# Index products with the expert's columns stationary and places in the item's own body, in a mixture-of-experts encoder on one Trainium2 core

## The chip, the cores and the metric

One core of a Trainium2 chip runs the whole program; the other seven do nothing. The core has TensorE (PE, products into PSUM), VectorE (DVE), ScalarE (ACT), GpSimd (POOL) and SyncE (SP), which only starts DMAs here, and 16 DMA engines. The metric is the device time of one execution in microseconds, as the median of several runs.

## What is computed

One encoder layer over 1024 tokens of width 1024: attention and pooling, then a mixture of 32 experts, top 4 each, exact, in f32. The part that matters here:

```python
    logits = (hf @ w_router + b_router).astype(jnp.float32)
    topv, topi = lax.top_k(logits, TOP_K)           # TOP_K = 4 of N_EXPERTS = 32
    gates = jax.nn.softmax(topv, axis=-1)
    ...
    def expert_block(args):
        e, tok, gt = args
        xb = hf[tok]
        g = xb @ w_gate[e] + b_gate[e]
        u = xb @ w_up[e] + b_up[e]
        g = jnp.minimum(g, SWIGLU_LIMIT)
        u = jnp.clip(u, -SWIGLU_LIMIT, SWIGLU_LIMIT)
        act = (u + 1.0) * (g * jax.nn.sigmoid(g * SWIGLU_ALPHA))
        y = act @ w_down[e] + b_down[e]
        return y * gt[:, None].astype(y.dtype)
    ...
    out = jnp.zeros((N, D), h.dtype).at[row_tok].add(y.reshape(P, D).astype(h.dtype))
```

## The kernel before

Attention, output projection and router take the first 540 us. Then an item is one expert with up to 128 of its tokens (slots). There are as many items as the data asks for, at least 32; the count and the tables of items (which expert, how many tokens, which layout) are made on the chip and read into registers. Each engine runs the item loop by itself, j being the item's number, and they meet only at semaphores. TensorE has four bodies, for 32, 64, 96 and 128 tokens, and branches to one of them (`run_item`); the other engines have one body for all. With fewer tokens the array is split by columns: a product with 64 or 32 stationary columns uses a half or a quarter of it, and the halves or quarters work on different columns of the expert's weights. So the rows of a result lie in PSUM by a layout that depends on the kind of item (three `KINDS`).

To know which tokens an item has, `compare` on VectorE makes a 0/1 matrix (`picks`, tokens by slots, eight blocks of 128 tokens, bf16) and `index` on TensorE multiplies it with six columns per token (`parts_e`: three whose sum is the token's number plus one, three whose sum is its gate). The stationary side is the picks block (128 columns), the moving side the six columns; out comes slots by six in bank 6 (line 1465). `index_parts` copies that to `idxb`. Out of it come two things:
- the row numbers (`row_numbers`, lines 1092 to 1095), by which POOL gathers the item's token rows with an indirect DMA (line 598), two items ahead; TensorE transposes them in two halves into bank 7 (`row_transposes`, line 1473), ScalarE moves them to `xT` (line 807);
- the places and gates in the item's own layout: `spread_index` multiplies `idxb` by 0/1 matrices, eight small products for all three kinds at once (line 1487), and `places` on VectorE (lines 1108 to 1115) takes those of the item's kind. They are made an item ahead (`later`), kept in `nextitem`, copied to `dest` and `dgate` near the end of VectorE's body, and used by ScalarE's scaled copy of the result (line 856) and POOL's scatter-add (line 642).

The order in a body of TensorE: waits; spread of item j+1; bias products (1540, 1547); first halves of gate and up (1554, 1566); `rows(0)`; index of item j+2; second halves, the hidden transposes (1574, `hidden`), `rows(1)`, bias of down (1583 to 1592), down (1604, 1615, 1627, 1639). VectorE per unit b of 256 columns: clamp and product (`unit`, 1184 to 1189), after ScalarE's sigmoid (825). ScalarE also chooses the next expert's bias rows (`choose`, 811), on which the next body waits (`s_chosen`). SP loads the weights of the next expert as soon as TensorE has released a quarter; its queue is only these loads in the stage of the items.

## Time and profile before

| | |
|---|---|
| time, median of 3 runs | 2234.3 us (2232.83 to 2234.88) |
| profiled execution, first to last instruction (span) | 2233.1 us |
| TensorE busy | 2168.6 us (97%) |
| VectorE busy | 645.9 us (29%) |
| ScalarE busy | 613.1 us (27%) |
| GpSimd busy | 460.4 us (21%) |
| HBM traffic | 504.73 MB, 226 GB/s |
| spread products (1487), busy | 30.8 us, 384 products |
| index products (1465), busy | 18.7 us, 392 of 6 columns |

The profile gives no time around the span of its execution; the span is 1.2 us under the median of the timed runs. Busy times of products overlap, since each is a pipeline: where the text speaks of what a group costs, it takes the distance between starts in the timeline. The largest waits of TensorE are in the first 560 us and in a few items of 32 tokens.

### The profile page before, as it was taken

How to read it: one execution, taken by the hardware profiler on the slowest of the kernel's cores; microseconds unless marked ns; L12 is line 12 of the kernel's file. 1: busy time of each engine (PE TensorE's matmuls, PEld its weight loads, DVE VectorE, ACT ScalarE, POOL GpSimd, SP SyncE). 2: the span in 40 equal slices, each digit the busy share in tenths (PEclk: the TensorE clock that was granted, in tenths of full speed). 3: DMA queues.
4: the chain of work that ended last, by engine and by line, in shares of the span. 5: the costliest groups of instructions: out<-in, count | busy, mean ns of one | idle time of the engine just before them, and what ended most of it. 6: DMA issues, size and time to landing. Idle time of an engine off the chain costs nothing.

```text
span 2233.1 us, 30784 instructions
## 1 busy us (share of the span) xinstructions
PE 2168.6 (97%) x10323; PEld 1007.6 (45%) x10324; DVE 645.9 (29%) x1868; ACT 613.1 (27%) x1208; POOL 460.4 (21%) x491
## 2 busy tenths in 40 slices
PE   8999999996999999999999899999999999999996
PEld 4444577543444344344434434434443444444443
DVE  2100599255322223121122212212112221222223
ACT  2000588311222322222223222322123221322223
POOL 1014011223121212212121221221122112122222
PEclk9999999997999999999999999999999999999998
DMA  7100300335568967858869795793889968677775
GB/s 265 44 36 0 116 1 1 103 122 207 201 202 296 361 223 245 303 172 325 304 214 363 229 371 190 246 363 112 328 314 373 359 225 283 252 254 263 258 263 187
DMA packets 150889, 501.08 MB, mean 224 GB/s; under 512 B 10570, under 2 KB 35935, under 8 KB 150303
## 3 DMA queue, kind: packets, MB, share of 16 engines
q1 hardware_dynamic: 115184, 445.20, 51.9%
q0 software_dynamic: 33792, 50.35, 11.0%
q10 hardware_dynamic: 1874, 5.02, 0.6%
q8 instruction: 24, 0.39, 0.1%
q14 instruction: 15, 0.11, 0.0%
HBM read 461.64 MB, written 43.09 MB: 226 GB/s over the span
## 4 chain that ended last, share of the span: by engine, by line
PE 93%; DMA 3%; DVE 2%; issue 1%; ACT 1%; POOL 0%; DVEq 0%; ACTq 0%; SPq 0%; POOLq 0%
PE psum L1566 41%; PE psum L1604 15%; PE psum L1294 10%; PE psum L1355 5%; PE psum L1615 4%; PE psum L1378 3%; PE psum L1344 3%; PE psum L1473 2%; DMA weights<-in_w_down 2%; PE psum L1574 2%; PE psum L1554 1%; PE psum L1627 1%; PE psum L1639 1%; PE psum L1387 1%; DMA weights<-in_w_up 1%
## 5 line engine op out<-in xcount | busy, mean ns | idle before, releaser
L1566 PE MATMUL psum<-weights,work 128*128 128x512 f32 (+2 forms) x3008 | 950.4, 595 | 0.0
L1566 PEld LDWEIGHTS psum<-weights,work 128*128 128x128 f32 (+2 forms) x3008 | 365.8, 159 | 487.6 <-issue 487.2
L642 POOL DMA_INDIRECT residual_rows<-work x184 | 287.6, 1563 | 457.2 <-ACT work L856 410.7
L1604 PE MATMUL psum<-weights,work 128*128 128x512 f32 x768 | 340.0, 595 | 0.0
L598 POOL DMA_INDIRECT work<-normed_rows,work x48 | 49.4, 1030 | 839.9 <-DVE work L1095 778.9
L1294 PE MATMUL psum<-weights 128*128 128x512 f32 x512 | 220.9, 593 | 1.3 <-DVE weights L928 1.3
L1604 PEld LDWEIGHTS psum<-weights,work 128*128 128x128 f32 x768 | 142.1, 190 | 166.2 <-issue 166.2
L1184 DVE TENSOR_SCALAR work<-psum 128x256 f32<-128x256 f32 x188 | 79.7, 424 | 417.8 <-ACT work L825 415.0
L825 ACT ACTIVATE work<-psum 128x256 f32<-128x256 f32 x188 | 71.9, 383 | 379.6 <-PE psum L1566 359.6
L807 ACT ACTIVATE work<-psum 128x512 f32<-128x512 f32 x96 | 57.6, 600 | 426.6 <-PE psum L1473 426.6
L1294 PEld LDWEIGHTS psum<-weights 128*128 128x128 f32 x512 | 96.8, 190 | 122.0 <-issue 120.4
L856 ACT ACTIVATE work<-psum,work 128x256 f32<-128x256 f32 x184 | 72.0, 474 | 278.7 <-PE psum L1604 205.7
L1102 DVE CAST work<-psum 128x6 bf16<-128x6 f32 x47 | 7.7, 165 | 458.1 <-PE psum L1465 456.3
L1355 PE MATMUL psum<-weights 128*128 128x512 f32 x256 | 112.7, 594 | 0.0
L829 ACT ACTIVATE work<-psum 128x256 f32<-128x256 f32 x188 | 72.4, 385 | 144.4 <-PE psum L1574 144.3
L1615 PE MATMUL psum<-weights,work 128*64 128x512 f32 x480 | 109.6, 598 | 0.0
L1108 DVE TENSOR_REDUCE work<-psum 128x8 f32 x47 | 8.7, 184 | 312.4 <-PE psum L1487 305.3
L1189 DVE SCALAR_TENSOR_TENSOR work<-work 128x256 f32<-128x256 f32 x188 | 80.1, 426 | 19.5
L970 DVE CUSTOM_DVE_ANT_0 work<-psum,weights 128x1024 f32<-128x1024 f32 x64 | 78.4, 1225 | 11.6 <-PE psum L1344 11.5
L722 ACT ACTIVATE work<-work,negmax 128x1024 f32<-128x1024 f32 x64 | 73.3, 1145 | 22.3 <-DVE negmax L974 22.3
L1186 DVE TENSOR_TENSOR work<-psum,work 128x256 f32<-128x256 f32 x188 | 77.9, 415 | 0.0
L1574 PEld LDWEIGHTS psum<-ident,work 128*128 128x128 f32 x284 | 36.9, 140 | 89.8 <-issue 85.0
(214 smaller groups left out, 1708.5 us busy)
## 6 DMA issues: line engine op xcount, KB each, us to landing
weights<-in_w_gate SPq DMA_DIRECT2D x64, 2048.0 KB
weights<-in_w_up SPq DMA_DIRECT2D x64, 2048.0 KB
weights<-in_w_down SPq DMA_DIRECT2D x64, 2048.0 KB, 10.4
weights<-in_w_in SPq DMA_DIRECT2D x8, 768.0 KB, 14.2
residual_rows<-x SPq DMA_DIRECT2D x9, 512.0 KB, 3.8
normed_rows<-work ACTq DMA_DIRECT2D x9, 512.0 KB, 3.9
x<-in_x SPq DMA_DIRECT2D x8, 512.0 KB, 9.6
bias_rows_repeated<-bias_rows SPq DMA_DIRECT2D x4, 1024.0 KB, 10.1
```

Of the source, the lines that this page charges most:

```text
L642: pl.indirect_dma_start(acc_d[:, :], bass.IndirectOffsetOnAxis(dest[:, b:b + 1], 0), yrow[:, b * BLK:(b + 1) * BLK], None, compute_op=ALU. ...
L722: act.activation(pr, pr, ACT.Exp, bias=negmax[:, c:c + 1], accum_out=expsum[:, c:c + 1]).then_inc(s_ex, 1)
L970: dve.tensor_tensor_reduce(out=prob[:, set_of(u), m, :], in0=PS[:, 2 * m * HALF:(2 * m + 2) * HALF], in1=bias[:, h, at:at + SEQ], scale=1. ...
L1184: dve.tensor_scalar(ucl[:, b, :], bank(b, BLK, BLK), LIMIT + 1.0, 1.0 - LIMIT, ALU.min, ALU.max).then_inc(s_ucl, 1)
L1186: dve.tensor_tensor(gact[:, b, :], bank(b, BLK), sig[:, b, :], ALU.mult).then_inc(s_sg, 1)
L1189: dve.scalar_tensor_tensor(hid[:, b, :], gact[:, b, :], ACT_LIMIT, ucl[:, b, :], ALU.min, ALU.mult).then_inc(s_hid, 1)
L1294: return pe.matmul(bank(4 + n % 4), lhs, rhs, start=(k == 0), stop=(k == DT - 1))
L1355: mm = pe.matmul(bank(n % 4), mixT[:, c, i * P:(i + 1) * P], w_out[:, c, q * HALF:(q + 1) * HALF], start=(c == 0), stop=(c == DT - 1))
L1566: mm = pe.matmul(out.rearrange("p (m n) -> p m n", m=2), xT[:, k, lo:lo + cols], wgu[:, :, k, blk * BLK:(blk + 1) * BLK], start=False, sto ...
L1574: mm = pe.transpose(bank(6, P, s * P), hid[:, b, s * P:(s + 1) * P], ident[:, :])
L1604: mm = pe.matmul(bank(4 + h), actT[:, k, :], wdn[:, k, h * HALF:(h + 1) * HALF], start=False, stop=(k == DT - 1))
L1615: mm = pe.matmul(PS[64 * h:64 * h + 64, 4 * HALF:5 * HALF], actT[:, 2 * b + s, 64 * c:64 * c + 64], wdn[:, k, h * HALF:(h + 1) * HALF], st ...
```

## The change

`index` is turned round: the six columns of the expert are stationary and the picks (128 slots) move. The eight products are dealt to four column groups, two after another in each, so that the result is six rows by 128 slots, four partial sums at partitions 0, 32, 64 and 96 of bank 6. To make the stationary side plain in memory VectorE copies the expert's columns to `parts_own` first (`own_parts`). The sum over the partial sums and parts comes with the next product: `sel` has ones in the rows that belong together. `place_of` multiplies the item's own 128, 64 or 32 slots with it, straight into the rows of the layout that the item needs, and only this one (one product with 128 tokens, two with 64, four with 32, two and four with 96). `next_rows` makes the row numbers' sums for the item after in one column of bank 7. The spread products, `spread`, `nextitem` and two reductions go away, as does a load of 384 KB in the router stage. The places are made in the item's own body on VectorE, ahead of unit 0, and the row numbers between unit 0 and unit 1. `s_idx` (index_ready) is now also awaited by the second half of the row transposes, as these write bank 7. At the start, the first two items' row numbers come from products of three columns in the old form (`first_rows`).

```diff
-            def index(n, e, width=6, picks=pickT, at=6):
-                pe.wait_ge(s_pick, max(n, 0) + 1 if isinstance(n, int) else n + 1)
-                for i in range(TT):
-                    mm = pe.matmul(bank(at, width, BLK), picks[:, i, :],
-                                   parts_e[:, e, i, 0:width].rearrange("p e c -> p (e c)"),
-                                   start=(i == 0), stop=(i == TT - 1))
-                return mm
+            def index(n, own=parts_own, picks=pickT, at=6):
+                pe.wait_ge(s_pick, n + 1)
+                if not isinstance(n, int) or n > 0:
+                    pe.wait_ge(s_own, n)
+                for r in range(2):
+                    for g in range(4):
+                        i = 4 * r + g
+                        mm = pe.matmul(index_out(at)[32 * g:32 * g + 6, :],
+                                       own[:, i, :], picks[:, i, :], start=(r == 0), stop=(r == 1))
+                mm.then_inc(s_ips, 1)
...
+                def place_of(blocks, slots, cols):
+                    n = slots.stop - slots.start
+                    for g in range(P // n):
+                        mm = pe.matmul(places_out[n * g:n * g + n, blocks, :].rearrange("p b c -> p (b c)"),
+                                       parts_now[:, slots], sel[:, cols], start=True, stop=True)
+                    return mm
...
+                def next_rows():
+                    pe.wait_ge(s_idxb, j + 3)
+                    pe.wait_ge(s_xT, 2 * j + 3)
+                    pe.matmul(next_out, parts_next, sel[:, 0:1], start=True, stop=True).then_inc(s_gps2, 1)
+
                 units = 2 if tokens == 32 else {64: 2, 96: 3, 128: 4}[tokens]
                 pe.wait_ge(s_aTm, UNIT * j + 1)
-                pe.wait_ge(s_found, j + 1)
-                spread_index(j + 1)
...
                 def rows(q):
                     if q == 0:
                         pe.wait_ge(s_xg, 16 * j + 32)
+                    if q == 1:
+                        pe.wait_ge(s_idx, j + 3)
...
                 rows(0)
-                pe.wait_ge(s_found, j + 2)
-                index(j + 2, bass.ds(e2, 1)).then_inc(s_ips, 1)
+                pe.wait_ge(s_idxb, j + 2)
+                pe.wait_ge(s_found, 2 * j + 2)
+                own_places()
+                index(j + 2)
...
                     gate_up_ends(0)
                     gate_up_ends(1)
                     next_item()
+                    next_rows()
                     hidden(0)
                     rows(1)
```

and in VectorE's body:

```diff
-                    kind = dve.value_load(items[0:1, bass.ds(j + (2 * TABLE + 1), 1)], min_val=0, max_val=KINDS - 1)
-                    places(chain, j + 1, kind)
+                    kind = dve.value_load(items[0:1, bass.ds(j + 2 * TABLE, 1)], min_val=0, max_val=KINDS - 1)
+                    dve.wait_ge(s_ips, j + 3)
+                    places(chain, kind)
+                    chain(dve.tensor_copy(parts_now, parts_next))
+                    dve.tensor_copy(parts_next, index_out(6)).then_inc(s_idxb, 1)
 
                     for b in range(UNIT):
+                        unit(j, b)
                         if b == 0:
-                            dve.wait_ge(s_ips, j + 3)
-                            index_parts(j + 2)
-                        unit(j, b)
-
-                    dve.wait_ge(s_xtp, 2 * j + 3)
-                    row_numbers(chain, idxb[:, 0:3])
+                            dve.wait_ge(s_gps2, j + 1)
+                            row_numbers(chain, next_out)
+                    dve.wait_ge(s_found, 2 * j + 4)
                     dve.wait_ge(s_added, j + 1)
-                    chain(dve.tensor_copy(dest, nextitem[:, 0:4]))
-                    chain(dve.tensor_copy(dgate, nextitem[:, 4:8]))
-                    shift_places(j + 1)
+                    chain(dve.tensor_copy(dest, later[:, 0:4]))
+                    dve.tensor_copy(dgate, later[:, 4:8]).then_inc(s_dest, 1)
                     item_slots(chain, bass.ds(e3, 1), bass.ds(j + 3, 1))
+                    own_parts(bass.ds(e3, 1)).then_inc(s_own, 1)
                     compare()
```

How the instructions stand. TensorE, head of the 64-token body, before (1487 the spread, 1547 the bias, 1566 gate and up):

```order
L1647 REGISTER_ALU [waits hidden_transposed]
L1478 REGISTER_ALU [waits places_ready]
L1487 MATMUL psum<-work 128x24 [waits index_parts_ready]
L1487 MATMUL psum<-work 128x12
L1487 MATMUL psum<-work 128x6 x6
L1650 ISA [waits expert_chosen]
L1651 ISA [waits xT_ready]
L1652 REGISTER_ALU [waits weights_in0]
L1547 MATMUL psum<-work 64x512 [waits hidden_ready]
L1547 MATMUL psum<-work 64x512 x3
```

The same place after (1540 is now the bias), and what follows it up to the index (1486 the row transposes, 1641 the places, 1479 the index):

```order
L1663 REGISTER_ALU [waits hidden_transposed]
L1664 ISA [waits expert_chosen]
L1665 ISA [waits xT_ready]
L1666 REGISTER_ALU [waits weights_in0]
L1540 MATMUL psum<-work 64x512 [waits hidden_ready]
L1540 MATMUL psum<-work 64x512 x3
```

```order
L1486 MATMUL psum<-ident,work 128x128 x3
L1684 REGISTER_ALU
L1641 MATMUL psum<-work 64x8 [waits places_ready,index_parts_ready]
L1641 MATMUL psum<-work 64x8
L1473 REGISTER_ALU
L1479 MATMUL psum<-work 6x128 [waits expert_parts_ready,pick_ready]
L1479 MATMUL psum<-work 6x128 x7
L1559 MATMUL psum<-weights,work 64x512 [waits weights_in1]
```

The eight spread products are gone from the head; two place products and eight index products with six result rows stand where eight index products with 128 result rows stood.

TensorE, the 64-token body between gate/up and the bias of down, before (1574 hidden transposes, 1473 row transposes):

```order
L1571 REGISTER_ALU
L1574 MATMUL psum<-ident,work 128x128 [waits hidden_transposed,hidden_ready]
L1574 MATMUL psum<-ident,work 128x128
L1664 REGISTER_ALU
L1473 MATMUL psum<-ident,work 128x128 [waits xT_ready]
L1473 MATMUL psum<-ident,work 128x128 x3
L1586 MATMUL psum<-work 64x512 [waits yrow_ready]
```

and after (1659 the next-rows product, 1567 hidden transposes, 1486 row transposes):

```order
L1658 REGISTER_ALU [waits index_parts_ready]
L1659 MATMUL psum<-work 128x1 [waits xT_ready]
L1564 REGISTER_ALU
L1567 MATMUL psum<-ident,work 128x128 [waits hidden_transposed,hidden_ready]
L1567 MATMUL psum<-ident,work 128x128
L1486 MATMUL psum<-ident,work 128x128 [waits xT_ready,index_ready]
L1486 MATMUL psum<-ident,work 128x128 x3
L1579 MATMUL psum<-work 64x512 [waits yrow_ready]
```

A product came in ahead of the hidden transposes, and the first row transpose now has index_ready among its waits.

VectorE, after, from the first unit to the second (1177 to 1182 a unit, 1102 to 1104 the row numbers; before, the units stood one behind the other and the row numbers after the fourth):

```order
L1182 SCALAR_TENSOR_TENSOR work<-work 128x256 [waits gate_act_ready,up_clamped]
L1204 REGISTER_ALU
L1102 SCALAR_TENSOR_TENSOR work<-psum,work 128x1 [waits next_rows_psum]
L1192 REGISTER_ALU
L1103 SCALAR_TENSOR_TENSOR work<-psum,work 128x1 [waits dve_step]
L1192 REGISTER_ALU
L1104 CAST work<-work 128x1 [waits dve_step]
L1176 REGISTER_ALU
L1177 TENSOR_SCALAR work<-psum 128x256 [waits sigmoid_ready]
```

The row numbers moved from the body's end to the place between the first two units, behind a product of TensorE's.

## Rows read from the trace of the kernel before

**Rows 1.** The page, part 4: shares of the chain that ended last, by engine.
```profile
PE 93%; DMA 3%; DVE 2%; issue 1%; ACT 1%; POOL 0%; DVEq 0%; ACTq 0%; SPq 0%; POOLq 0%
```

**Rows 2.** Groups by line, shapes apart, TensorE: count | busy us, mean ns | idle.
```profile
L1566 PE MATMUL psum<-weights,work 128*128 128x512 f32 x1536 | 680.1, 596 | 0.0
...
L1615 PE MATMUL psum<-weights,work 128*64 128x512 f32 x480 | 109.6, 598 | 0.0
...
L1566 PE MATMUL psum<-weights,work 128*32 128x512 f32 x512 | 58.2, 595 | 0.0
L1639 PE MATMUL psum<-weights,work 128*32 128x256 f32 x512 | 34.5, 411 | 7.4 <-DMA weights<-in_w_down 7.4
```

**Rows 3.** Timeline, TensorE, 64-token item: start us, busy us, engine, line, operation, count.
```profile
1208.72 0.34 PE L1465 MATMUL psum<-work 128*128 x8
1208.99 7.09 PE L1566 MATMUL psum<-weights,work 128*64 128x512 f32 x32
1216.01 0.44 PE L1574 MATMUL psum<-ident,work 128*128 128x128 f32 x2
1216.29 0.60 PE L1473 MATMUL psum<-ident,work 128*128 128x128 f32 x4
...
1219.38 5.37 PE L1615 MATMUL psum<-weights,work 128*64 128x512 f32 x24
1224.69 0.35 PE L1487 MATMUL psum<-work 128*128 128x24 bf16 x8
1224.97 0.30 PE L1540 MATMUL psum<-work 32*32 32x256 bf16 x8
1225.20 3.66 PE L1554 MATMUL psum<-weights,work 128*32 128x256 f32 x64
```

**Rows 4.** Timeline, TensorE, inside a 128-token item.
```profile
1265.86 0.34 PE L1465 MATMUL psum<-work 128*128 x8
1266.07 7.11 PE L1566 MATMUL psum<-weights,work 128*128 128x512 f32 x16
...
1285.15 10.46 PE L1604 MATMUL psum<-weights,work 128*128 128x512 f32 x24
1295.45 0.34 PE L1487 MATMUL psum<-work 128*128 128x24 bf16 x8
```

**Rows 5.** Timeline, a 32-token item's end and the next head, several engines.
```profile
1407.94 0.42 DVE L1189 SCALAR_TENSOR_TENSOR work<-work 128x256 f32<-128x256 f32 x1
...
1408.48 0.30 PE L1574 MATMUL psum<-ident,work 128*128 128x128 f32 x1 [0.16 <-DVE work L1189]
...
1408.62 0.63 PE L1473 MATMUL psum<-ident,work 128*128 128x128 f32 x4
...
1412.30 1.18 ACT L811 ACTIVATE work<-work 128x1024 bf16 x1
...
1413.03 0.16 DVE L1094 SCALAR_TENSOR_TENSOR work<-work 128x1 f32<-128x1 f32 x1
1413.22 0.15 DVE L1095 CAST work<-work 128x1 uint32<-128x1 f32 x1
...
1413.38 0.35 PE L1487 MATMUL psum<-work 128*128 128x24 bf16 x8
...
1413.86 0.40 PE L1547 MATMUL psum<-work 32*128 32x512 bf16 x4
```

**Rows 6.** Timeline, TensorE, index of the last item.
```profile
2185.09 1.09 PE L1465 MATMUL psum<-work 128*128 x8 [0.51 <-DVEq L1224]
...
2186.05 7.11 PE L1566 MATMUL psum<-weights,work 128*128 128x512 f32 x16
```

**Rows 7.** Waits of TensorE: us in total, times, longest us.
```profile
PE psum L1639 <- DMA weights<-in_w_down: 7.4, 2, 4.6
```

**Rows 8.** Timeline, TensorE, head and rows of item 0.
```profile
557.10 0.38 PE L1487 MATMUL psum<-work 128*128 128x24 bf16 x8 [3.03 <-issue]
...
564.17 0.65 PE L1473 MATMUL psum<-ident,work 128*128 128x128 f32 x4 [1.07 <-DMA work<-normed_rows,work]
```

More of the change, by code:

```diff
@@ L183, in encoder_kernel @@
         idx = small(1).bitcast(U32)
-        new, empty, keep0 = small(1), small(1), small(1)
-        idxb = small(4).bitcast(BF16)
-        found = small(8).rearrange("p (a b) -> p a b", a=2)
-        lost = small(4)
-        later, nextitem = small(8), small(8)
+        new, empty = small(1), small(1)
+        parts_now, parts_next = (small(CHUNK // 2).bitcast(BF16) for _ in range(2))
+        found, lost, later = small(4), small(4), small(8)
         dest = small(4).bitcast(U32)
         dgate = small(4)
-        tables = small(24 + 2 * EXPERTS)
+        tables = small(40 + 2 * EXPERTS)
         place, away, of_row = tables[:, 0:12], tables[:, 12:24], tables[:, 24:24 + EXPERTS]
         of_place = tables[:, 24 + EXPERTS:24 + 2 * EXPERTS]
+        sel_rows = tables[:, 24 + 2 * EXPERTS:]
         items = small(3 * TABLE)[0:1, :].bitcast(I32)
@@ L1105, in places, with first_row_numbers @@
-            def places(chain, n, kind):
-                dve.wait_ge(s_rps, n + 1)
-                src = PS[:, bass.ds(kind * 24 + (6 * HALF + BLK + 8), 24)]
-                chain(dve.tensor_reduce(found.rearrange("p a b -> p b a"),
-                                        src.rearrange("p (b a c) -> p b a c", b=UNIT, a=2), AX_X, ALU.add))
-                chain(dve.scalar_tensor_tensor(lost, found[:, 0, :], 1.0, away[:, bass.ds(kind * 4, 4)],
+            def first_row_numbers(src):
+                link(dve.tensor_reduce(new, src, AX_X, ALU.add))
+                row_numbers(link, new)
@@ L1111, in places @@
+            def places(chain, kind):
+                chain(dve.scalar_tensor_tensor(lost, places_out[:, :, 0], 1.0, away[:, bass.ds(kind * 4, 4)],
                                                ALU.is_lt, ALU.mult))
-                chain(dve.scalar_tensor_tensor(found[:, 0, :], found[:, 0, :], float(UNIT),
+                chain(dve.scalar_tensor_tensor(found, places_out[:, :, 0], float(UNIT),
                                                place[:, bass.ds(kind * 4, 4)], ALU.mult, ALU.add))
-                chain(dve.tensor_tensor(later[:, 0:4], found[:, 0, :], lost, ALU.add))
@@ L1115, in places @@
[L1115 to L1116 removed]
+                dve.tensor_tensor(later[:, 0:4], found, lost, ALU.add).then_inc(s_found, 1)
+                dve.tensor_copy(later[:, 4:8], places_out[:, :, 1]).then_inc(s_found, 1)
             compare(pick0)
@@ L1800 @@
     slots = np.stack([p + 0 * b, np.where(b < 2, p % 64, 32 * b + p % 32), 32 * b + p % 32], 1)
-    spread = np.stack([np.arange(P), np.arange(P) % 64] + [32 * n + np.arange(P) % 32 for n in range(UNIT)])
-    spread = (np.arange(P)[:, None, None] == spread[None, :, :]).reshape(P, 6 * P)
+    part = np.arange(P)[:, None] % 32
+    sel = np.concatenate([np.tile(np.concatenate([part < 3, (part >= 3) & (part < 6)], 1), (1, UNIT)),
+                          np.zeros((P, 2 * UNIT))], 1)
     of_row = np.arange(P)[:, None] % EXPERTS == np.arange(EXPERTS)[None, :]
```

142 lines of the change are left out of this document (72 added, 70 removed).

## Prediction

> **What bounds the kernel now.** Read the chain of waits first: TensorE holds 93% of it, and nearly all in the f32 products of the expert items [rows 1]. So an edit is worth what it does to TensorE's own stream, plus the places where TensorE stands. Next, the groups of TensorE's lines with the shapes kept apart give the mix of items. An f32 product leaves two records, and a body has 32 products of line 1566 at full width, so 1536 records are 24 items of 128 tokens; the halves (line 1615, 16 products) are 15 items, of which 8 are of 96 tokens (line 1566 at 32 columns) and 7 of 64; line 1639 gives 8 items of 32 tokens [rows 2]. That is 47 items. Then the timeline of TensorE inside one item of each kind, read by starts: what a group costs is the start of the next group less its own start, since busy times overlap. Last the list of TensorE's waits, which has little in it: two waits for w_down of 7.4 us in all inside 32-token items are the largest [rows 7].
>
> **What today's small products cost.** In a 128-token item the eight index products run from 1265.86 to 1266.07, 0.21 us, 0.026 each, between neighbours that also use the whole array [rows 4]. In a 64-token item the same eight take 0.27 because the next product uses 64 columns [rows 3]: so 0.06 to 0.07 for a change of the array's form on leaving. The eight spread products take 0.28 (1224.69 to 1224.97), a change of form included [rows 3]. A burst in halves pays more on its way out: 24 records of line 1615 last 5.31 us, and 24 full-width ones 10.30, whose half is 5.15, so up to 0.16 [rows 3, 4]. A change of form therefore lies between 0.06 and 0.16. I take 0.09, near the lower, which is the direct reading.
>
> The Trainium skill, "TensorEngine Tiling (Array Packing)", section "Key Properties", says that changing the tiling mode, and not only the tile, drains the engine. By that rule the 0.06 us above is the drain, and the trace agrees; it speaks against this change, which brings two more mode changes into 39 items. The same page's "Instruction Overhead" puts some 60 cycles under every product, however few columns move; at that skill's 2.4 GHz this is 0.025 us, an estimate, and the 0.026 of the row agrees. If it also holds for four column groups side by side, the turned index costs what it cost, eight times 0.026.
>
> **The change, part by part.**
> (a) The eight spread products at each item's head go. Before 128-token predecessors (23 of them, the last item having no follower) TensorE saves 0.21, the form change to the bias products staying. After 64 and 96 tokens (15) the detour through the full form goes too: 0.21 + 0.09 = 0.30. After 32 tokens it is different: the head of the next item stands at 1413.86, 0.48 after the spread's start, not 0.28, because ScalarE's choice of the bias rows (line 811) ends at 1413.48 and its wait blocks TensorE's queue [rows 5]. There the spread is hidden and its removal gives nothing, except in the two 32-token items that wait for w_down anyway [rows 7]: 0.30 each. Sum: 23 x 0.21 + 15 x 0.30 + 2 x 0.30 = 9.9 us gained.
> (b) Index turned: eight products, six columns stationary, 128 moving, in four column groups. No such product is in the trace. The nearest: eight 32x32 products that move 256 columns take 0.23 with the change of form [rows 3], so 0.16 alone and half, 0.08, for half the columns; from above, the 0.21 of today. Taken: 0.14, the middle, as neither row is nearer. Places: one product (128 tokens), two (64), six in two forms (96), four (32), 0.026, 0.05, 0.10, 0.05. Two form changes are added in every kind but 32 tokens, whose neighbours use 32 columns already. Net against today: 128: 0.026 + 0.18 + 0.14 - 0.21 = +0.14; 64: +0.16; 96: +0.21; 32: -0.02. With 23, 7, 8 and 8 items: 3.2 + 1.1 + 1.7 - 0.2 = 5.8 us lost. With both ends of both prices it is between 0 and 14.
> (c) One product for the next rows: 39 x 0.026 = 1.0 us lost; in 32-token items it fits into the 0.16 us that TensorE waits for VectorE there [rows 5].
> (d) The wait that comes in. The second half of the gathered rows is transposed into bank 7, where the next-rows product has just put its column. So this transpose now waits for index_ready, which VectorE signals three instructions after it has seen the product. The order shows it: in the 64-token body only two transposes stand between the product and the wait. Price: product 0.16 (a lone one's duration), handed over 0.05, three steps at 0.19, the last 0.15, 0.53 [rows 5], handed back 0.12 (VectorE's last step ends 1408.36, TensorE starts 1408.48 [rows 5]): 0.87 from the product's start. In the 64-token item the two transposes take 0.28 (1216.01 to 1216.29 [rows 3]), so TensorE stands some 0.60 us; in the 32-token item the transpose would start 0.3 after the product, 1408.62, and comes at about 1409.17: 0.55 [rows 5]. Behind it stand the bias of down, the down products and the second hidden transposes. VectorE's second unit can be late by no more than the three steps, 0.53, so it adds nothing to what TensorE is late. Two of the 32-token items wait for w_down afterwards, and it drowns. 7 x 0.60 + 6 x 0.55 = 7.5 us lost. In 96 and 128 tokens a unit's half of gate and up stands in between (8 records at 10.30/24 are 3.4 us, [rows 4]): nothing. Bounds: 0.3 if the handovers overlap, 0.8 with a slow first step: 4 to 10 us.
> (e) VectorE: the places (five steps), two copies of the index and one of the expert's parts now stand between the index and the first unit. At 0.19 to 0.22 a step that is 1.5 to 1.8 us. Even in the 32-token item the first unit waits for half of a group of 3.66 us (64 records, [rows 3]) and for its sigmoid. Cover enough; without it up to 0.3 in 8 items, 2.4 us. The dest copies and the comparison come 0.8 us earlier in the body. POOL's gather is released by the second transposes and no longer by the body's end; TensorE hardly waits for it, so that is worth nothing. SP's queue has one issue less.
> (f) Last item: the index waits 0.51 us for VectorE to come out of its empty turns, and then takes 0.96 instead of 0.21 [rows 4, 6]. The new waits are filled by the body before, so of 1.47 some 0.35 is left: 1.1 us gained. The next-rows product waits for that exit, but has 7 us.
> (g) Start: item 0 waited for the first places; it no longer does. TensorE stood 3.03 us until 557.10 for that, and then 1.07 us until 564.17 for the second gather [rows 8]. The numbers of this gather now come from products of three columns ahead of the index of six, whose places and spread they no longer follow: earlier by some six VectorE steps, 1 to 1.5 us. Item 0 can start earlier by part of the 3.03, as its head meets register loads that were hidden. The later of the two decides. Taken 1.3 us gained, bounds 0 and 3.
>
> Sum against the profiled span of 2233.1 us: -9.9 + 5.8 + 1.0 + 7.5 - 1.1 - 1.3 = +2.0, 2235.1. The median of the timed runs, 2234.3, lies 1.2 above the span; with the same 1.2 the forecast is 2236.3, in round numbers 2236.
>
> **Rivals.**
> 1. Slower: the form changes cost the 0.16 of the burst in halves [rows 3, 4]. The place is the index between rows and gate/up in the 39 items of 64, 96 and 128 tokens: 39 x 2 x 0.07 = 5.5 us more, less 17 x 0.07 = 1.2 in (a): 2240.6; with the turned index at 0.21 besides, 47 x 0.07 = 3.3, 2243.9. It decides (slower) from 0.13 a change on. For it: four small groups must all have left before the full form starts. Against: the direct reading is 0.06. The Trainium skill's rule on mode switches, above, stands behind this one.
> 2. Faster: column groups start together (the eight 32x32 products are over in 0.23 with their change of form) and the loads of six columns are nothing, so the index is 0.08 and a change 0.06: 47 x 0.06 + 39 x 2 x 0.03 = 5.2 less, +0.5 in (a): 2231.6; with the new wait at 0.3 instead of 0.6, another 3.6 less, 2228.0. For it: [rows 3]'s short group. Against: three dependent VectorE steps can hardly be shorter than 0.53.
> 3. The change doesn't give what its removal says: the head of every item, like that after 32 tokens, is held by a wait behind which the spread hid. Then (a) is lost: 2246. For it: 1413.86 [rows 5]. Against: after 64 and 128 tokens the heads follow at 0.28 without idle [rows 3].
>
> **Chances and range.** Forecast 0.50 (own range 2232 to 2240), rival 1 0.26, rival 2 0.17, rival 3 0.07. What a measurement here can tell from no change is about 0.2%, 4.5 us: 2229.8 to 2238.8. Faster than that: most of rival 2 and a little of the forecast, 0.17. Slower: rivals 1 and 3 and a small part of the forecast, 0.35. Same: 0.48. The range 2228 to 2243 leaves out the far ends of rivals 1 and 2, and rival 3.
>
> **What would show it.** In the changed profile: the head of an item after a 128-token one 0.2 us nearer to the down products, after a 32-token one not nearer; index from start to the next start 0.2 to 0.25 in a 128-token item; TensorE's waits with VectorE as releaser ahead of the row transposes, 13 to 15 times, some 8 us in all, a row that does not exist today; the 1.07 us for the gather and the half microsecond in the last item gone or changed. Wrong would be the forecast if that wait is absent, or if the short groups between two forms take over 0.4.

## The result: 0.2% slower, and the profile after

| | before | changed |
|---|---|---|
| median of 20 timed runs each | 2234.41 us (2231.98 to 2236.94) | 2238.92 us (2236.8 to 2241.66) |
| ratio, 95% interval | | 1.0021 [1.0015, 1.0027] |
| profiled execution: span, own time | 2233.1 us | 2236.2 us, 2238.2 us |
| TensorE busy | 2168.6 us, 97%, 10323 instructions | 2166.5 us, 97%, 10112 instructions |

The forecast was 2236.0 (2228 to 2243). The time lies in the range, 2.9 us above the forecast and a tenth of a microsecond over the bound from which "slower" was counted (2238.8). The interval of the ratio excludes 1: the changed kernel is slower, by 3.4 to 6.0 us. Between the profiled executions the spans differ by only 3.1 us, and the reason stands at the end of this section.

First the chain of waits of the changed kernel, which answers [rows 1]: shares of the span by engine, then by line.

```profile
PE 93%; DMA 3%; DVE 2%; ACT 1%; issue 1%; POOL 0%; ACTq 0%; DVEq 0%; SPq 0%; POOLq 0%
PE psum L1559 42%; PE psum L1597 14%; PE psum L1297 10%; PE psum L1358 5%; PE psum L1608 4%; PE psum L1381 3%; PE psum L1347 3%; PE psum L1486 2%; PE psum L1547 2%; DMA weights<-in_w_down 2%; PE psum L1567 2%; PE psum L1620 1%; PE psum L1390 1%; DMA weights<-in_w_up 1%; PE psum L1540 1%
```

The bound is the same: TensorE holds 93%. In the changed kernel line 1486 makes the transposes of the gathered rows, 1479 the turned index, 1641 the places, 1659 the next-rows product, 1559 and 1547 gate and up, 1567 the transposes of the hidden rows, 1597, 1608, 1620 and 1632 down, 1540 and 1533 the head's bias products. Then TensorE's waits (who waited for whom, total us, times, longest):

```profile
PE psum L1632 <- DMA weights<-in_w_down: 6.8, 2, 3.9
...
PE psum L1547 <- DMA weights<-in_w_up: 5.4, 1, 5.4
PE psum L1486 <- DVE work L1104: 4.8, 14, 0.5
PE psum L1486 <- DMA work<-normed_rows,work: 4.0, 2, 2.3
...
PE psum L1540 <- ACT work L817: 2.2, 6, 0.4
```

The row with line 1104 is new. Line 1104 is VectorE's last step of the row numbers, the one that signals index_ready: 14 times TensorE stands before the second row transposes until it is done. The last row is the ScalarE wait that stood hidden behind the spread [rows 5].

One 64-token item of the changed kernel, TensorE alone (start, busy us, line, shapes, count, idle before). It is the item of [rows 3]:

```profile
1202.46 0.41 PE L1540 MATMUL psum<-work 32*64 32x512 bf16 x4
1202.80 7.09 PE L1559 MATMUL psum<-weights,work 128*64 128x512 f32 x32
1209.82 0.66 PE L1486 MATMUL psum<-ident,work 128*128 128x128 f32 x4
1210.40 0.20 PE L1641 MATMUL psum<-work 128*64 128x8 bf16 x2
1210.53 0.28 PE L1479 MATMUL psum<-work 128*6 128x128 bf16 x8
1210.75 7.09 PE L1559 MATMUL psum<-weights,work 128*64 128x512 f32 x32
1217.77 0.18 PE L1659 MATMUL psum<-work 128*128 128x1 bf16 x1
1217.81 0.42 PE L1567 MATMUL psum<-ident,work 128*128 128x128 f32 x2
1218.58 0.66 PE L1486 MATMUL psum<-ident,work 128*128 128x128 f32 x4 [0.35 <-DVE work L1104]
1219.16 0.40 PE L1579 MATMUL psum<-work 32*64 32x512 bf16 x2
...
1221.73 5.37 PE L1608 MATMUL psum<-weights,work 128*64 128x512 f32 x24
1227.03 0.30 PE L1533 MATMUL psum<-work 32*32 32x256 bf16 x8
```

Read it by starts. The item takes 1227.03 - 1202.46 = 24.57 us; before it took 24.10. The head of the next item stands 5.30 after the last down group began, where it stood 5.31 + 0.28 [rows 3]. Against that, the two hidden transposes hold 1217.81 to 1218.58, 0.77 instead of 0.28.

What each kind of item gained or lost, from the first bias product of one to that of the next, in the two profiled executions:

| kind | items | each | sum |
|---|---|---|---|
| up to the first head | | | -0.63 |
| 128 tokens | 23 | +0.01 | +0.22 |
| 64 tokens | 7 | +0.47; one with a wait for w_up +0.73 | +3.53 |
| 96 tokens | 8 | -0.04 to +0.14 | +0.45 |
| 32 tokens, no weight wait | 5 | +0.35 to +0.42 | +1.9 |
| item 0 (32 tokens) | 1 | +1.05 | +1.05 |
| 32 tokens with a weight wait | 2 | -0.40, -1.83 | -2.2 |
| last item | 1 | -1.2 | -1.2 |

The sum is the 3.1 us between the spans. Most of the -1.83 doesn't belong to the change. The last down group of that item, changed kernel and kernel before (start, busy, idle before):

```profile
1249.51 1.93 PE L1632 MATMUL psum<-weights,work 128*32 128x256 f32 x32 [2.86 <-DMA weights<-in_w_down]
```

```profile
1247.71 3.33 PE L1639 MATMUL psum<-weights,work 128*32 128x256 f32 x32 [2.83 <-DMA weights<-in_w_down]
```

Both wait 2.8 us for w_down; then the same 32 records last 1.93 us in one execution and 3.33 in the other, and the mean granted clock over those records was 1.00 in the first (1249.5 to 1251.5) and 0.57 in the second (1247.7 to 1251.05). This item is also uneven from kernel to kernel: in the experiments below it lies between 1.88 us under the kernel before and 0.67 over. Without the two 32-token items that wait for weights the profiled executions differ by 5.3 us, and the medians of twenty runs by 4.5. That also corrects the 1.2 us that I put around the span: the timed runs have about 2.0 around theirs (2238.2 - 2236.2 in the profiled one), and the profiled span of before was itself some 0.7 longer than its usual one (an estimate: 2233.1 against 2234.41 - 2.0).

### The profile page after: what moved, and what is told of

It reads as the page before. It is cut to its first block, busy times and chain, and to the rows that moved or that the text cites. A ratio compares the mean times of both kernels' runs of the same rounds, so it can differ in the third digit from the quotient of the medians.

```text
span 2236.2 us, 29897 instructions
## 1 busy us (share of the span) xinstructions
PE 2166.5 (97%) x10112; PEld 986.9 (44%) x10113; DVE 632.2 (28%) x1821; ACT 614.2 (27%) x1208; POOL 460.7 (21%) x491
## 4 chain that ended last, share of the span: by engine, by line
PE 93%; DMA 3%; DVE 2%; ACT 1%; issue 1%; POOL 0%; ACTq 0%; DVEq 0%; SPq 0%; POOLq 0%
PE psum L1559 42%; PE psum L1597 14%; PE psum L1297 10%; PE psum L1358 5%; PE psum L1608 4%; PE psum L1381 3%; PE psum L1347 3%; PE psum L1486 2%; PE psum L1547 2%; DMA weights<-in_w_down 2%; PE psum L1567 2%; PE psum L1620 1%; PE psum L1390 1%; DMA weights<-in_w_up 1%; PE psum L1540 1%
## 5 line engine op out<-in xcount | busy, mean ns | idle before, releaser
L1111 DVE SCALAR_TENSOR_TENSOR work<-psum,work 128x4 f32<-128x4 f32 x47 | 7.6, 163 | 878.3 <-PE psum L1479 878.3
L1297 PEld LDWEIGHTS psum<-weights 128*128 128x128 f32 x512 | 96.8, 190 | 122.0 <-issue 120.4
L1358 PEld LDWEIGHTS psum<-weights 128*128 128x128 f32 x256 | 47.4, 190 | 54.1 <-issue 54.1
L1381 PEld LDWEIGHTS psum<-work 128*128 128x128 f32 x512 | 59.7, 191 | 24.3 <-issue 22.8
```

The lines of the kernel that those rows point to most:

```text
L1297: return pe.matmul(bank(4 + n % 4), lhs, rhs, start=(k == 0), stop=(k == DT - 1))
L1358: mm = pe.matmul(bank(n % 4), mixT[:, c, i * P:(i + 1) * P], w_out[:, c, q * HALF:(q + 1) * HALF], start=(c == 0), stop=(c == DT - 1))
L1381: mm = pe.matmul(bank(6, P), aT[:, k, :], vv[:, k, h * VD:(h + 1) * VD], start=(k == 0), stop=(k == TT - 1))
```

## The experiments

The theory after the result (A): TensorE's stream is nearly level (the spread's removal pays for the turned index and the form changes), and the loss of 4.5 us is the wait for index_ready. The rival (B): the wait is only where the loss shows, and small groups between two forms of the array are what costs. Eight kernels ran. Each was timed beside the kernel before on the same chip; that stood at 2233.99 us for the first four and at 2233.71 for the last four.

### e1: the next-rows product in a bank of its own

The wait exists because the product's column lies in bank 7, into which the second row transposes go. Here it goes to bank 5, which is free until down's bias:

```diff
-        rows_out, next_out = bank(6, 3, 400), bank(7, 1)
+        rows_out, next_out = bank(6, 3, 400), bank(5, 1)
@@ next_rows
-                    pe.wait_ge(s_xT, 2 * j + 3)
+                    pe.wait_ge(s_yr, UNIT * j + UNIT)
@@ rows(q)
-                    if q == 1:
-                        pe.wait_ge(s_idx, j + 3)
@@ down_bias, 128 tokens
+                        pe.wait_ge(s_idx, j + 3)
```

> The changed kernel with the next-rows column in bank 5, which no row transpose writes: the second row transposes no longer wait for index_ready (the 128-token body waits for it ahead of its bias of down, where it is long there). Theory A (the wait for index_ready in the 13 items of 64 and 32 tokens carries the loss): a 64-token item falls from 24.57 back by 0.45 to 24.1, a 32-token one from 14.15 by 0.2 to 0.35 (VectorE's second unit stays late behind the row numbers), together 4.5 to 5.5 us less than the changed kernel, within 1 us of the kernel before. Rival B (the small products and form changes around the index carry it): items of 64 and 32 tokens stay as they are, within 1 us of the changed kernel, 4 us over the kernel before.

Measured: 2234.01 us (2232.09 to 2235.79), ratio to before 1.0002 [0.9993, 1.0011]. The loss of 4.5 us is gone. The same 64-token item, from the index on:

```profile
1206.19 0.20 PE L1642 MATMUL psum<-work 128*64 128x8 bf16 x2
1206.32 0.28 PE L1479 MATMUL psum<-work 128*6 128x128 bf16 x8
1206.53 7.09 PE L1559 MATMUL psum<-weights,work 128*64 128x512 f32 x32
1213.55 0.18 PE L1660 MATMUL psum<-work 128*128 128x1 bf16 x1
1213.59 0.42 PE L1567 MATMUL psum<-ident,work 128*128 128x128 f32 x2
1213.84 0.60 PE L1486 MATMUL psum<-ident,work 128*128 128x128 f32 x4
1214.37 0.40 PE L1580 MATMUL psum<-work 32*64 32x512 bf16 x2
```

The hidden transposes take 0.25 and the row transposes 0.53 to the next start: nothing waits. Up to the next-rows product the block is the same as in the changed kernel, so the gain stands behind it. Against the changed kernel, items of 64 tokens fell by 0.57 to 0.59 and those of 32 by 0.47 to 0.53, more than the 0.45 and the 0.2 to 0.35 expected. Against the kernel before, items of 64 tokens are 0.10 to 0.12 shorter, those of 32 tokens 0.05 to 0.17 shorter, those of 128 and 96 longer by 0.01 and 0.05, always leaving aside item 0 and the items in which or before which TensorE waits for weights. A holds. B falls as an account of the loss, but the remainder shows that the form changes eat most of what the spread's removal gave.

### e2: and VectorE's row numbers one unit later

```diff
@@ VectorE, units of the body
-                        if b == 0:
+                        if b == 1:
                             dve.wait_ge(s_gps2, j + 1)
@@ down_bias
+                    if tokens > 64:
+                        pe.wait_ge(s_idx, j + 3)
```

> As the kernel with bank 5, and the row numbers on VectorE after its second unit instead of ahead of it (96 and 128 tokens wait for index_ready ahead of the bias of down). Theory A with VectorE's second unit as a second part: items of 32 tokens fall by another 0.1 to 0.2 us, 1 us in all, the rest stays. Rival: if ScalarE's choice of bias rows bounds these items alone, nothing changes in them. Rival B: no difference at all.

Measured: 2235.26 us (2232.31 to 2236.57), ratio 1.0007 [0.9998, 1.0016]. The 32-token items stood 0.11 to 0.17 under the kernel before and those of 64 tokens where e1 had them; item 0 was 0.63 above before. Three of the five 32-token items without a weight wait were 0.05 to 0.06 shorter than in e1 and two were the same; 0.1 to 0.2 had been expected. In the time there is no gain that can be told from e1: once nothing waits for the three small steps, where they stand on VectorE matters little.

### e3: the kernel before, with each body's eight spread products twice

```diff
@@ spread
+                if not isinstance(n, int):
+                    rows(0, 0, 0, 4)
+                    rows(1, 1, 0, 2)
+                    rows(4, 1, 2)
+                    rows(5, 1, 3)
+                    for b in range(UNIT):
+                        mm = rows(2 + b, 2, b)
                 mm.then_inc(s_rps, 1)
```

> The kernel before with the eight spread products of each body issued twice (same values). It measures what such a group costs at an item's head. As the forecast had it: 0.21 more after items of 128, 64 and 96 tokens (38 of them), 8.0 us, and 0 to 0.1 after those of 32 tokens, where ScalarE's choice of the bias rows covers it. Rival (heads are held by a wait or by TensorE's sequencer in other kinds too, as the changed kernel's 96-token items hint, whose removal of the group saved only 0.07): 0.21 after 128 and 64 only, near 6.3 us, 96 free.

Measured: 2242.91 us (2239.96 to 2244.39), ratio 1.0037 [1.0023, 1.005]. The head after a 64-token item, TensorE:

```profile
1353.56 5.37 PE L1622 MATMUL psum<-weights,work 128*64 128x512 f32 x24
1358.87 0.55 PE L1487 MATMUL psum<-work 128*128 128x24 bf16 x16
1359.35 0.39 PE L1554 MATMUL psum<-work 32*128 32x512 bf16 x4
```

Sixteen take 0.48 to the next start where eight took 0.28: 0.20 for a set, after items of 128 and 64 tokens alike, and 0.12 to 0.22 after 96, so the rival in which those heads are free falls. At the head after a 32-token item the gap from the spread to the bias products stayed at 0.48, so there a second set too hides behind ScalarE's choice, and there alone. But the 32-token items grew by 0.46 to 0.60 in another place: ScalarE's first sigmoid came 2.56 us after the start of the second-half group (1408.61 to 1411.17) instead of 2.01 (1404.66 to 1406.67), although both groups are 64 records of 3.66 us. No run explains this, and it stays open; so the total of this run is not 46 times one set.

### e4: the changed kernel, with the turned index products twice

```diff
@@ index
-                for r in range(2):
+                for r in list(range(2)) * (1 if isinstance(n, int) else 2):
```

> The changed kernel with the eight turned index products of each body issued twice (same values), so without any further change of form. It separates the products from the form changes. If the four column groups stream side by side: two rounds of 128 columns, 0.11 us per item, 5 us in all. If each product has the 0.026 us that the untiled small ones have: 0.21, 9.8 us. The forecast had 0.14, 6.6 us.

Measured: 2243.36 us (2242.29 to 2244.36), ratio 1.0045 [1.003, 1.006]. In a 64-token item:

```profile
1208.50 0.20 PE L1641 MATMUL psum<-work 128*64 128x8 bf16 x2
1208.62 0.40 PE L1479 MATMUL psum<-work 128*6 128x128 bf16 x16
1208.95 2.37 PE L1559 MATMUL psum<-weights,work 128*64 128x512 f32 x10
```

Sixteen reach to the next group in 0.33 and eight in 0.22: eight more products cost 0.11 us, and so it is in items of 128 and 96 tokens, within 0.01. The same price shows without any repeating: in 32-token items of the changed kernel, whose neighbours use 32 columns too, the eight take 0.11 up to gate and up. Of the 0.21 us that the turned index takes in a 128-token item, 0.11 is thus the products and 0.10 the way back to the full form. "TensorEngine Tiling (Array Packing)", section "Instruction Overhead", in the Trainium skill puts some 60 cycles under each product (0.025 us at that skill's 2.4 GHz, an estimate; eight in a row would be 0.20). Here eight in four column groups took 0.11, so in this case the overhead did not add up over the groups.

### e5: the wait removed by order instead of by a bank

```diff
@@ 64 tokens
                     gate_up_ends(0)
+                    next_rows()
                     gate_up_ends(1)
                     next_item()
-                    next_rows()
```

> The changed kernel with the next-rows product in items of 64 tokens ahead of the second unit's half of gate and up instead of behind it; nothing else. Theory: the second row transposes of such an item then find the row numbers written (the half lasts 1.7 us, the chain on VectorE some 0.9), so the wait of 0.5 us goes; the half of two column groups is now split by a product of 128 columns, which is one more change of form out and one back in, 0.15 to 0.18 us. Items of 64 tokens -0.30 to -0.35 us against the changed kernel, 7 of them -2.1 to -2.5 us: about 2236.5. Rival: a change of form costs nothing between products that wait for nothing, and the items come out 0.5 us shorter, -3.4 us. A second rival: the product waits for parts_next or for VectorE there, and the gain is lost: 0.

Measured: 2237.02 us (2235.24 to 2239.75), ratio 1.0016 [1.0007, 1.0026]. The item:

```profile
1209.57 3.65 PE L1559 MATMUL psum<-weights,work 128*64 128x512 f32 x16
1213.16 0.18 PE L1659 MATMUL psum<-work 128*128 128x1 bf16 x1
1213.27 3.65 PE L1559 MATMUL psum<-weights,work 128*64 128x512 f32 x16
1216.85 0.44 PE L1567 MATMUL psum<-ident,work 128*128 128x128 f32 x2
1217.13 0.60 PE L1486 MATMUL psum<-ident,work 128*128 128x128 f32 x4
```

The row transposes follow the hidden ones at 0.28, without idle, so the wait can be undone by order alone. From the start of the second half to the hidden transposes it is 7.28 us instead of 7.06: the split costs 0.22, a little over the expected 0.15 to 0.18. (The half behind the product lasts 3.58 us, 1213.27 to 1216.85, not the 1.7 expected, so the cover was larger than thought.) Six of the seven items are 0.33 to 0.34 us shorter than in the changed kernel, within the theory's 0.30 to 0.35; the rival with 0.5 and the one with 0 both fall. The seventh waits for w_up.

### e7: index ahead of places

If a change of form has a price whatever the product, the order of two independent small groups matters. After the row transposes (whole array) come the places (columns as the item's) and the index (32 columns), then gate and up in two column groups where the item has 64 or 96 tokens. With the index first, the places already stand in the form of what follows:

```diff
@@ 96 tokens
-                        place_of(slice(0, 2), slice(0, 64), slice(0, 4))
-                        mm = place_of(slice(2, 4), slice(64, 96), slice(6, 10))
+                        place_of(slice(2, 4), slice(64, 96), slice(6, 10))
+                        mm = place_of(slice(0, 2), slice(0, 64), slice(0, 4))
@@ body (index_psum is then signalled by the last place product)
-                own_places()
                 index(j + 2)
+                own_places()
```

> e1_bank5 with the index products ahead of the places products (and, after 96 tokens, the 32-column places ahead of the 64-column ones). What follows the block is the second half of gate and up, which runs in two column groups in items of 64 and 96 tokens (in 96 for its first two units). Theory: what the block costs beyond its products are changes of form, each about 0.07 to 0.10 us whatever the product. Then items of 64 and 96 tokens lose one change (128 columns, 32, 64, 64 instead of 128, 64, 32, 64): -0.07 to -0.10 us each against e1_bank5, 15 items, -1.1 to -1.5 us together; items of 128 and 32 tokens stay within 0.03. The time is 1.0 to 1.5 us under that of e1_bank5, 2232.5 to 2233.0 if the kernel before stands at 2234.0. Rival: the cost is one of each group of products as such (its first weight load and its fill), not of the change: then nothing moves, within 0.02 us for each item.

Measured: 2233.31 us (2231.08 to 2234.79), ratio to before 0.9998 [0.9989, 1.0007]. The block in the 64-token item:

```profile
1206.82 0.28 PE L1479 MATMUL psum<-work 128*6 128x128 bf16 x8
1207.04 0.20 PE L1643 MATMUL psum<-work 128*64 128x8 bf16 x2
1207.09 7.06 PE L1560 MATMUL psum<-weights,work 128*64 128x512 f32 x32
```

The whole block, index and places, lasts 0.27 up to gate and up (1206.82 to 1207.09); in e1 it lasted 0.34 (1206.19 to 1206.53). From the first row transpose to the next-rows product, the stretch that holds the block and no head, all seven 64-token items are 0.09 to 0.10 shorter than in e1 and all eight of 96 tokens 0.13 to 0.14; items of 128 tokens are 0.01 to 0.02 longer and those of 32 the same, one that waits for weights in this stretch aside. The theory's sign and places are right and the price is at the upper end or, at 96 tokens, above it. One change is saved in either kind (128 columns, 64, 32, 64 became 128, 32, 64), so why it is worth 0.03 more at 96 tokens stays open. The rival, nothing moves, falls. In the medians the gain cannot be seen; the items show it.

### e8: e7, and a shorter prologue

```diff
@@ VectorE, prologue
+            link(dve.tensor_copy(parts_next[:, 0:3 * TT],
+                                 parts_e[:, bass.ds(e1, 1), :, 0:3].rearrange("p e i c -> p (e i) c")))
             compare()
@@ first_rows(1) on TensorE
-  parts_e[:, e, i, 0:3]
+  parts_next[:, 3 * i:3 * i + 3]
```

TensorE's own read of the expert's number, `second`, goes with it.

> e7_swap, and in the prologue the first-rows products of item 1 read from a copy of the expert's token columns at a fixed place (VectorE makes it ahead of the comparison, about 0.1 us more on it) instead of at a column read from a register. Theory: TensorE's sequencer sets the 1.07 us from the first to the last of these eight products; without the register operations they take 0.4 to 0.5, so that the second row transposes of the prologue and with them the gather of item 1 are issued 0.3 to 0.5 us earlier, and the wait of item 0's row transposes for that gather (1.66 us in the changed kernel) falls by as much: 0.3 to 0.5 us under e7_swap. Rival: the gather runs next to the loads of w_down and lands when these leave it room: issued earlier, it only takes longer, and the time is that of e7_swap.

Measured: 2232.16 us (2230.69 to 2234.62), ratio to before 0.9994 [0.9985, 1.0003]. The prologue of the changed kernel on TensorE:

```profile
552.34 1.07 PE L1468 MATMUL psum<-work 128*128 x8 [0.49 <-DVE work L1094]
553.27 1.10 PE L1486 MATMUL psum<-ident,work 128*128 128x128 f32 x4
...
564.72 0.65 PE L1486 MATMUL psum<-ident,work 128*128 128x128 f32 x4 [1.66 <-DMA work<-normed_rows,work]
```

And that of e8:

```profile
552.52 0.38 PE L1471 MATMUL psum<-work 128*128 128x3 bf16 x8 [0.98 <-DVE work L1094]
552.75 1.09 PE L1490 MATMUL psum<-ident,work 128*128 128x128 f32 x4
...
564.06 0.65 PE L1490 MATMUL psum<-ident,work 128*128 128x128 f32 x4 [1.04 <-DMA work<-normed_rows,work]
```

The eight products take 0.23 to the next group instead of 0.93. Reading from the copy changes the place in memory too, but that is not it: the eight for item 0, which the changed kernel reads out of `parts_e` at a fixed column, are busy 0.35 us (from 541.21), like the 0.38 here. So the register operations had set the pace. GpSimd's issue of the gather of item 1, and the start of the transposes that read it:

| | issued | transposes | between |
|---|---|---|---|
| before | 555.93 | 564.17 | 8.24 |
| changed | 555.27 | 564.72 | 9.45 |
| e1 | 555.15 | 563.62 | 8.47 |
| e7 | 555.57 | 564.41 | 8.84 |
| e8 | 554.75 | 564.06 | 9.31 |

Against e7 the first head came 0.89 us earlier and item 0 took 0.54 longer: 0.35 is left. Over the five kernels the issue moves by 1.2 us and the transposes by 1.1, in no order. What was expected as the rival is the nearer: issued earlier, the gather took longer next to the loads of w_down (before and changed, the DMA engines are fully busy from 555 to 561). The prologue gives what of it lies before the first head, less what the gather takes back.

### e9: e1, with the next-rows product twice

```diff
-                    pe.matmul(next_out, parts_next, sel[:, 0:1], start=True, stop=True).then_inc(s_gps2, 1)
+                    for _ in range(2):
+                        mm = pe.matmul(next_out, parts_next, sel[:, 0:1], start=True, stop=True)
+                    mm.then_inc(s_gps2, 1)
```

> e1_bank5 with the next-rows product issued twice in each item that has it. I had put one at 0.026 us, and the gaps showed about 0.08 for the first. Theory: the product itself costs its 0.03 (one streamed column behind a weight load of 128), and the other 0.05 belongs to its place between two forms; the second one then adds 0.03 for each item, 46 items (39 of them in which nothing else is late), +1.2 us over e1_bank5. Rival: a weight load of 128 rows that nothing covers, with one column behind it, costs 0.08 each time: +3.1 to +3.7 us.

Measured: 2235.61 us (2234.42 to 2237.95), ratio 1.001 [1.0001, 1.002]. Items of 128 tokens grew by 0.02 to 0.04 against e1 (20 of 23), those of 64 by 0.02 to 0.04 (one that waits for w_up aside), those of 96 by 0.02 at the median. The second product costs some 0.03, as the theory had it, and the rival's 0.08 falls: the product was priced rightly and its place was not.

## Why the prediction came out as it did

The new wait was forecast with its place, its number and its size. The exchange on TensorE's own stream was not: without the wait the forecast's terms add up to a gain of 5.5 us, the traces give some 2.2, and in e1, where the wait is gone, the median shows none (0.02 over the kernel before, within about 2 us either way). The forecast came out 2.9 us short. The terms, with what the two traces give for each:

| term | forecast | measured | how |
|---|---|---|---|
| (a) spread gone | -9.9 | about -8.1 | 23 x 0.18, 7 x 0.28, 96 tokens 1.28 in all, 6 x 0.02, 2 x 0.3 |
| (b) index, places, forms | +5.8 | about +4.9 | 23 x 0.11, 7 x 0.155, 8 x 0.19, 8 x -0.03 |
| (c) next-rows product | +1.0 | about +2.1 | 23 x 0.08, 15 x 0.02 |
| (d) wait for index_ready | +7.5 | about +6.5 | 7 x 0.57, 6 x 0.42 |
| (e) VectorE's places | 0 | 0 | no new wait |
| (f) last item | -1.1 | -1.2 | |
| (g) start | -1.3 | about 0 | -0.63 up to the first head, +0.67 in item 0 |

Item 0 grew by 1.05; 0.38 of that is the new wait and stands in (d).

**(a) failed after 96 tokens.** I gave these heads the same 0.30 as those after 64 tokens. What they gained depends on the item that follows. From the start of the last down group to the next head:

| next item | heads | before | changed | gained |
|---|---|---|---|---|
| 96 tokens | 2 | 3.88 | 3.63 | 0.25 |
| 128 tokens | 2 | 3.90 | 3.71 and 3.72 | 0.19 and 0.18 |
| 64 tokens | 3 | 3.90 to 3.95 | 3.82 and 3.83 | 0.07 to 0.13 |
| 32 tokens | 1 | 3.93 | 3.84 | 0.09 |

A head of the first kind and the one with the smallest gain in the changed kernel, then the latter in the kernel before:

```profile
924.65 3.66 PE L1620 MATMUL psum<-weights,work 128*32 128x256 f32 x64
928.28 0.73 PE L1540 MATMUL psum<-work 32*64 32x512 bf16 x8
...
1328.04 3.66 PE L1620 MATMUL psum<-weights,work 128*32 128x256 f32 x64
1331.87 0.41 PE L1540 MATMUL psum<-work 32*64 32x512 bf16 x4 [0.16 <-issue]
```

```profile
1327.60 3.66 PE L1627 MATMUL psum<-weights,work 128*32 128x256 f32 x64
1331.19 0.35 PE L1487 MATMUL psum<-work 128*128 128x24 bf16 x8
1331.50 0.41 PE L1547 MATMUL psum<-work 32*64 32x512 bf16 x4
```

In the last pair the spread followed the down products at 3.59 and the head came at 3.90; now the head comes at 3.83, with 0.16 of idle that the trace puts down to issue. The four heads ahead of items of 64 and 32 tokens have 0.16 to 0.18 of it, the other four none. So in four heads something that the trace files under issue stood behind the spread, as ScalarE's choice did after 32 tokens: rival 3 is in part right of them. I had weighed it by the heads after 64 and 128 tokens alone and had read no row of a head after 96. What it is was not tried and stays open; it also moves with the kernel, as in e1 the three heads ahead of 64 tokens come at 3.78 to 3.79 without any idle marked. The second part of the miss is the full-form heads, 0.18 instead of 0.21: with no spread behind them the 24 down products take 10.40 up to the head instead of 10.30.

**(b) right in its sum, and put together wrongly.** The turned index was taken at 0.14 and a change at 0.09 each way. e4 gives 0.11 for the eight products and 0.10 for the way back; the way in costs 0.07 to 0.08 (in the 64-token item the row transposes reach the places in 0.58 and reached the index in 0.50; in 128-token items the one place product takes 0.10 up to the index, where a lone product ahead of its own form takes 0.03). e7, which moves little but the order, saves 0.10 in each 64-token item. The rule in "TensorEngine Tiling (Array Packing)", section "Key Properties", of the Trainium skill, that a changed tiling mode drains the engine, agrees with that. Rivals 1 and 2 had a change at 0.16 and 0.06, and neither is right.

**(c) mis-sized, by where it stands.** One product was put at 0.026, the pace of eight in a row. e9 confirms 0.03 for the second of two. But in a 128-token item the group before it comes 0.02 later, it takes 0.03, and the two hidden transposes behind it 0.25 instead of 0.22. So a lone product between long ones costs 0.08, with what its neighbours lose.

**(d) the step that decided, right.** The size (0.60 and 0.55; measured 0.57 and 0.47 to 0.53 against e1, with what the transposes behind it lose), the number of times (13 to 15; 14) and the place came as worked out from rows 5: the product, three steps of VectorE, two handovers. In the changed kernel VectorE's steps begin at 1217.98, 1218.17 and 1218.37 in the 64-token item, and TensorE starts at 1218.58:

```profile
1217.98 0.16 DVE L1102 SCALAR_TENSOR_TENSOR work<-psum,work 128x1 f32<-128x1 f32 x1 [1.83 <-PE psum L1659]
1218.17 0.16 DVE L1103 SCALAR_TENSOR_TENSOR work<-psum,work 128x1 f32<-128x1 f32 x1
1218.37 0.15 DVE L1104 CAST work<-work 128x1 uint32<-128x1 f32 x1
```

The predicted 0.87 from product to transposes is 0.81 here (1217.77 to 1218.58). The table of waits shows 4.8 us for it, not 8: it lists only the idle before the instruction, and the instruction's own earlier start is missing from it. Read by starts the loss is larger than the idle. e1 takes this wait away and the time with it. Against the kernel before, the 32-token items lose only 0.42: in e1 their second row transposes stand 0.12 nearer to the start of the second halves than before the change (3.90 for 4.02 in item 8). That gain was in no term of the forecast.

**(e) held:** the ScalarE and VectorE rows of the bodies show no new wait of TensorE besides the two named.

**(g) failed twice.** Of the 1 to 1.5 us by which the gather was to be earlier, 0.66 came. It waits for the second row transposes, and these stood behind eight products read through a register, at 0.93 us where a fixed column needs 0.23 (e8). And the 0.66 us of an earlier issue brought no earlier landing (9.45 instead of 8.24 us): the transposes that read it started 0.55 us later. I had treated this transfer as if it had a latency of its own. The DMA engines were fully busy around it, and the changed kernel issued the w_down loads ahead of it at 550.27 instead of 549.54; how much each of the two did was not tried. What item 0 lost there it got back at its index (0.15 up to gate and up instead of 0.74), which no term had.

**The time around the span:** 1.2 us was the distance of one execution from a median of others. It had to be read from runs that list both; these have 2.0.

The errors: (a) 1.8, (g) 1.3 and (c) 1.1 too good, (b) 0.9, (d) 1.0 and (f) 0.1 too bad, together 2.2. The medians differ by 4.5 where the sum said 2.0, so 2.5; the rest of the 2.9 is rounding and the base. That (b) and (d) were a little high hid nearly half of what the other three missed: that the time fell so near the forecast was in part luck.

## What to carry to other kernels

Before a result is put in a PSUM bank, look at who writes that bank next: a reader of three small steps turned a product of 0.03 us into 0.5 us of standing, 14 times. Another bank gave it all back, and the product one group earlier gave back somewhat over half (0.33 of 0.57 in a 64-token item). Small products between long ones are priced by the forms on both sides, 0.07 to 0.10 us a change, so order independent small groups to leave in the form of what follows, and check each kind of head for a wait that the removed work had covered.

## What the runs showed of the hardware

- Eight products of 6 stationary and 128 moving columns in four column groups cost 0.11 us together (e4), about half of eight of 128 stationary and 6 moving in the full form (0.21).
- A change of form between products that wait for nothing: 0.10 us out of four column groups (e4), 0.09 to 0.14 for one saved by order (e7), 0.22 for the way into the full form and back out with the product between (e5; the product's 0.04 stands in both kernels).
- Eight products whose three moving columns are found through a register took 0.93 us after a wait of TensorE, and 0.23 from a fixed column (e8).
- After a wait for DMA of 2.8 us the same 32 records took 1.93 us at a granted clock of 1.00 and 3.33 at 0.57, in two executions with the same work.
- Open: the 0.55 us by which a repeated spread set delayed ScalarE's first sigmoid in 32-token items (e3), the 0.16 to 0.18 us of issue at four of the eight heads after 96 tokens, and the 0.03 us more that e7 saved at 96 tokens.
